# The gates' projection of a decoder step by one level of Strassen's scheme

## What was changed

A pair of column tiles (one of each gate) against all tokens is taken as a 2 x 2 block product: weights by row half and gate, tokens by row half and token half (516 each). Instead of eight block products the kernel makes seven, on sums: `t2`, `t3`, `t4` and an overwritten quarter of `xT` are sums of tokens, made once by VectorE; `s2`, `s3`, `s4` and an overwritten half of a weight tile are sums of weights, made by VectorE for every pair of tiles. Each product is 4 matmuls over 258 tokens, so a pair of tiles takes 2 x 7 products; results are combined by five additions on VectorE and two copies on ScalarE per seven products. One product goes into a slot between attention steps. The four block letters and numbers below (X1, V6, ...) name the PSUM bank and the product. The overwritten quarter of `xT` is stored to DRAM first and read back after its last use.

```diff
-        rope_tmp = ring45.rearrange("p a c -> p (a c)")[:, 0:T]
+        rope_tmp = krT
+        HT, QT = T // 2, T // 4
+        ring45_off = Z3 + 2 * 4 * T + 4 * KD * P
+        gate_st.insert(1, at(ring45_off, T))
+        t2, t3 = at(Z3, 4, HT), at(Z3 + 4 * HT, 4, HT)
+        t4_01 = at(Z1 + 7 * T, 2, HT)
+        t4 = [t4_01[:, 0, :], t4_01[:, 1, :], at(Z2 + 7 * D, HT), at(Z0 + KD * T, HT)]
+        s2 = at(ring45_off + T, 4, P)
+        s3_012, s3_3 = at(ring45_off + T + 4 * P, 3, P), at(Z0 + KD * T + HT, P)
+        s4_012, s4_3 = at(Z2 + 7 * D + HT, 3, P), at(Z0 + KD * T + HT + P, P)
+        s3 = [s3_012[:, k, :] for k in range(3)] + [s3_3]
+        s4 = [s4_012[:, k, :] for k in range(3)] + [s4_3]
...
-        PRE = 6
-        PAIR_FILLS = ((4, 3, 3, 3),) + ((3, 3, 3, 3),) * 5 + ((3, 3, 3, 0), (0, 3, 2, 3))
+        PRE = 2
+        PAIR_PRODS = (((1, 1, 1, 1),) * 5 + ((1, 1, 1, 0),) * 2 + ((0, 0, 0, 0),),) * (NPAIR - 1) + (((1, 1, 1, 1),) * 3 + ((1, 1, 1, 0),) * 4 + ((0, 1, 0, 1),),)
+        PRODS = ("X1", "V6", "Y5", "V7", "X2", "V4", "Y3")
+        NPROD = 4 * len(PRODS)
+        assert all(PRE + sum(map(sum, v)) == NPROD for v in PAIR_PRODS)
+        BANK = {"X": GB, "Y": GB + 1, "V": GB + 2}
...
+        def product(p, m):
+
+            return 6 + (NPROD + 6) * p + m
...
+        def prods_before(p, i, k):
+
+            return PRE + sum(map(sum, PAIR_PRODS[p][:i])) + sum(PAIR_PRODS[p][i][:k])
...
+            sp.wait_ge(xt_act, NT)
+            sp.dma_start(x_high, xT[:, 0:4, HT:T]).then_inc(x_kept, 16)
...
+            def operands(name, half, u, k):
+
+                w1, w2 = wring[:, 2 * half, :, :], wring[:, 2 * half + 1, :, :]
+                low, high = slice(QT * u, QT * (u + 1)), slice(HT + QT * u, HT + QT * (u + 1))
+                return {"X1": (w1[:, k, :], xT[:, k, low]), "X2": (w1[:, 4 + k, :], xT[:, 4 + k, low]),
+                        "V6": (s2[:, k, :], t2[:, k, low]), "V7": (s3[k], t3[:, k, low]), "V4": (w2[:, 4 + k, :], t4[k][:, low]),
+                        "Y5": (w2[:, k, :], xT[:, k, high]), "Y3": (s4[k], xT[:, 4 + k, high])}[name]
 
             def gate_fill(p, lo, hi):
 
                 for m in range(lo, hi):
-                    j, k = divmod(m, KD)
-                    s, b = divmod(j, 3)
-                    if m % (3 * KD) == 0:
-                        pe.wait_ge(wgate_ld[s], 16 * (p + 1))
-                    n = gate_chunk(p, j)
-                    out = next_chunk(n) if k == 0 else psum[:, GB + n % 3, 0:SP3]
-                    ins = mm(out, wring[:, s, k, :], xT[:, k, b * SP3:(b + 1) * SP3], start=(k == 0), stop=(k == KD - 1))
-                    if k == KD - 1:
-                        ins.then_inc(chunk_done, 1)
+                    turn, n = divmod(m, 7)
+                    half, u = divmod(turn, 2)
+                    name, g = PRODS[n], 2 * p + half
+                    if name == "X1":
+                        pe.wait_ge(wgate_ld[2 * half], 16 * (p + 1))
+                        pe.wait_ge(wgate_ld[2 * half + 1], 16 * (p + 1))
+                        pe.wait_ge(chunk_act, x_copies(p, turn - 1, 1) if turn else q_copies(p, 1, 2))
+                    elif name == "V6":
+                        pe.wait_ge(s_dve, S_SUMS + 2 * g + 1)
+                        if turn:
+                            pe.wait_ge(gate_dve, merges(p, turn - 1, 4))
+                    elif name == "Y5":
+                        if turn:
+                            pe.wait_ge(gate_dve, merges(p, turn - 1, 5))
+                    elif name == "V7":
+                        pe.wait_ge(gate_dve, merges(p, turn, 1))
+                    elif name == "X2":
+                        pe.wait_ge(chunk_act, x_copies(p, turn, 0))
+                    elif name == "V4":
+                        pe.wait_ge(gate_dve, merges(p, turn, 2))
+                    else:
+                        pe.wait_ge(s_dve, S_SUMS + 2 * g + 2)
+                        pe.wait_ge(gate_dve, merges(p, turn, 3))
+                    for k in range(4):
+                        held, moved = operands(name, half, u, k)
+                        ins = mm(psum[:, BANK[name[0]], 0:QT], held, moved, start=(k == 0 and name in ("X1", "V6", "Y5")),
+                                 stop=(k == 3), skip_group_check=True)
+                    ins.then_inc(chunk_done, 1)
...
             def project_q(p, hh):
 
                 pe.wait_ge(wuq_ld[hh], 48 * (p + 1))
+                if p and hh == 0:
+                    pe.wait_ge(chunk_act, x_copies(p - 1, 3, 1))
+                    pe.wait_ge(gate_dve, merges(p - 1, 3, 5))
                 for b in range(3):
-                    out = next_chunk(q_chunk(p, hh, b))
+                    if hh:
+                        pe.wait_ge(chunk_act, q_copies(p, 0, b))
                     for k in range(3):
-                        ins = mm(out, wuq[hh][:, k, :], cqT[:, k, b * SP3:(b + 1) * SP3], start=(k == 0), stop=(k == 2))
+                        ins = mm(psum[:, GB + b, 0:SP3], wuq[hh][:, k, :], cqT[:, k, b * SP3:(b + 1) * SP3], start=(k == 0), stop=(k == 2))
                     ins.then_inc(chunk_done, 1)
...
+            pe.wait_ge(x_kept, 32)
...
+                for m in range(lo, hi):
+                    turn, n = divmod(m, 7)
+                    half, u = divmod(turn, 2)
+                    d1 = gate_st[stage_of(p, half)][:, QT * u:QT * (u + 1)]
+                    if PRODS[n] == "X1":
+                        act.wait_ge(chunk_done, product(p, m) + 1)
+                        if u == 0:
+                            act.wait_ge(gate_out[stage_of(p, half)], 16 * p)
+                        nc.scalar.copy(d1, psum[:, BANK["X"], 0:QT]).then_inc(chunk_act, 1)
+                    elif PRODS[n] == "V4":
+                        act.wait_ge(chunk_done, product(p, m - 1) + 1)
+                        act.wait_ge(gate_dve, merges(p, turn, 4))
+                        nc.scalar.copy(d1, psum[:, BANK["X"], 0:QT]).then_inc(chunk_act, 1)
...
+            dve.wait_ge(x_kept, 16)
+            dve.wait_ge(proj_done, NPRE)
+            b11, b12, b21, b22 = xT[:, 0:4, 0:HT], xT[:, 0:4, HT:T], xT[:, 4:8, 0:HT], xT[:, 4:8, HT:T]
+            link(tt(t3, b22, b12, ALU.subtract))
+            link(tt(t2, t3, b11, ALU.add))
+            tt(t4_01, b21[:, 0:2, :], t2[:, 0:2, :], ALU.subtract)
+            for k in (2, 3):
+                tt(t4[k], b21[:, k, :], t2[:, k, :], ALU.subtract)
+            link(tt(b12, b12, b11, ALU.subtract))
+
+            def sums_of(g):
+
+                p, half = divmod(g, 2)
+                w1, w2 = wring[:, 2 * half, :, :], wring[:, 2 * half + 1, :, :]
+                dve.wait_ge(wgate_ld[2 * half], 16 * (p + 1))
+                dve.wait_ge(wgate_ld[2 * half + 1], 16 * (p + 1))
+                if g:
+                    dve.wait_ge(chunk_done, product((g - 1) // 2, 14 * ((g - 1) % 2) + 10) + 1)
+                tt(s3_012, w1[:, 0:3, :], w2[:, 0:3, :], ALU.subtract)
+                link(tt(s3_3, w1[:, 3, :], w2[:, 3, :], ALU.subtract))
+                link(tt(w2[:, 0:4, :], w2[:, 0:4, :], w2[:, 4:8, :], ALU.add))
+                tt(s2, w2[:, 0:4, :], w1[:, 0:4, :], ALU.subtract).then_inc(s_dve, 1)
+
+            def sum_left(g):
+
+                half = g % 2
+                w1 = wring[:, 2 * half, :, :]
+                dve.wait_ge(s_dve, S_SUMS + 2 * g + 1)
+                if g:
+                    dve.wait_ge(chunk_done, product((g - 1) // 2, 14 * ((g - 1) % 2) + 13) + 1)
+                tt(s4_012, w1[:, 4:7, :], s2[:, 0:3, :], ALU.subtract)
+                tt(s4_3, w1[:, 7, :], s2[:, 3, :], ALU.subtract).then_inc(s_dve, 1)
+
+            sums_of(0)
+            sum_left(0)
+
+            def merged(p, lo, hi):
+
+                for m in range(lo, hi):
+                    turn, n = divmod(m, 7)
+                    half, u = divmod(turn, 2)
+                    name, g = PRODS[n], 2 * p + half
+                    low, high = slice(QT * u, QT * (u + 1)), slice(HT + QT * u, HT + QT * (u + 1))
+                    d1, d2 = gate_st[stage_of(p, half)], gate_st[2]
+                    x, y, v = (psum[:, BANK[c], 0:QT] for c in "XYV")
+                    if name in ("V6", "V7", "V4", "Y3"):
+                        dve.wait_ge(chunk_done, product(p, m) + 1)
+                    if name == "V6":
+                        dve.wait_ge(chunk_act, x_copies(p, turn, 0))
+                        tt(d1[:, high], v, d1[:, low], ALU.add).then_inc(gate_dve, 1)
+                    elif name == "V7":
+                        if u == 0:
+                            dve.wait_ge(gate_out[2], 16 * g)
+                        tt(d2[:, high], v, d1[:, low], ALU.add).then_inc(gate_dve, 1)
+                        dve.wait_ge(gate_dve, merges(p, turn, 2))
+                        tt(d2[:, high], y, d2[:, high], ALU.add).then_inc(gate_dve, 1)
+                        if u == 1 and g + 1 < 2 * NPAIR:
+                            sums_of(g + 1)
```

(95 more changed lines are left out.)

## What the kernel has to compute

```python
p = x @ w_in
b_g, c_g, h, cq, ckv, kr, g_conv, g_attn = jnp.split(p, _IN_SPLITS, axis=-1)
...
m = jax.nn.sigmoid(g_conv) * y_conv + jax.nn.sigmoid(g_attn) * y_attn
return m @ w_o
```

## The kernel as it stood

| | before |
|---|---|
| median of 3 runs | 1775.27 us (1772.91 to 1775.78) |
| profiled execution | 1764.69 us, span 1762.9 us |
| TensorE matmul busy | 1696.1 us (96%) |
| TensorE weight load busy | 977.2 us (55%) |
| VectorE busy | 536.5 us (30%) |
| ScalarE busy | 357.0 us (20%) |
| gate products (L952), first and last start | 148.9 and 547.0 us |
| gate products (L952), matmul records, busy | 768, 244.9 us |

### Profiler output for the unedited kernel

One profiled execution on the slowest core, in us unless ns is written; L12 is line 12 of the kernel. 1 busy time (PEld: TensorE's weight loads), 2 busy tenths in 40 slices (PEclk: granted clock), 3 DMA queues, 4 the chain that ended last, 5 costly groups with the idle time before them and its releaser, 6 DMA issues.

```text
span 1762.9 us, 21779 instructions
## 1 busy us (share of the span) xinstructions
PE 1696.1 (96%) x9101; PEld 977.2 (55%) x9102; DVE 536.5 (30%) x1080; ACT 357.0 (20%) x690; POOL 163.1 (9%) x169
## 2 busy tenths in 40 slices
PE   7999999999999999999999999999999999999890
PEld 5556666666666666666666555554444444444340
DVE  1434242423422323232312454541112122221125
ACT  1122323223231121222121111101111111111115
POOL 1000000000001431111000000001111111111110
PEclk9999999999999999999999999989999999999995
DMA  7101111020114454332253442297999999999985
GB/s 209 50 24 40 49 36 49 25 79 30 61 49 138 162 187 172 132 132 108 70 198 108 155 158 84 94 376 279 390 369 387 383 396 385 388 388 392 382 298 201
DMA packets 103347, 335.47 MB, mean 190 GB/s; under 512 B 24346, under 2 KB 68450, under 8 KB 86868
## 3 DMA queue, kind: packets, MB, share of 16 engines
q1 hardware_dynamic: 88516, 274.11, 41.2%
q0 software_dynamic: 13568, 55.78, 9.9%
q10 hardware_dynamic: 1168, 4.23, 0.6%
HBM read 306.84 MB, written 34.45 MB: 194 GB/s over the span
## 4 chain that ended last, share of the span: by engine, by line
PE 90%; DMA 5%; DVE 2%; issue 1%; ACT 1%; POOL 0%; SPq 0%; DVEq 0%; POOLq 0%; ACTq 0%
PE psum L952 13%; PE psum L1062 9%; PE psum L1331 8%; PE psum L1336 7%; PE psum L1214 6%; PE psum L1228 5%; PE psum L1363 4%; PE psum L1357 4%; PE psum L989 4%; PE psum L877 3%; PE psum L1099 3%; PE psum L962 2%; DMA arena<-in_w_up 2%; PE psum L1007 2%; PE psum L1344 2%; PE psum L996 2%
## 5 line engine op out<-in xcount | busy, mean ns | idle before, releaser
L952 PE MATMUL psum<-arena 128*128 128x344 f32 x768 | 244.9, 456 | 0.0
L1062 PE MATMUL psum<-arena 128*128 128x344 f32 x576 | 182.3, 458 | 0.0
L952 PEld LDWEIGHTS psum<-arena 128*128 128x128 f32 x768 | 137.9, 190 | 63.8 <-issue 8.5
L1336 PE MATMUL psum<-arena 128*64 128x512 f32 x320 | 141.6, 595 | 0.7 <-ACT arena L1644 0.7
L1337 PE MATMUL psum<-arena 128*64 128x512 f32 x320 | 141.6, 595 | 0.0
L1331 PE MATMUL psum<-arena 128*128 128x512 f32 x320 | 139.8, 595 | 0.2 <-DVE arena L2213 0.2
L1062 PEld LDWEIGHTS psum<-arena 128*128 128x128 f32 x576 | 103.2, 190 | 53.0 <-issue 11.2
L1214 PE MATMUL psum<-arena 128*128 128x344 f32 x384 | 113.9, 460 | 1.1 <-ACT arena L1614 1.1
L1331 PEld LDWEIGHTS psum<-arena 128*128 128x128 f32 x320 | 60.0, 190 | 72.6 <-issue 72.1
L1228 PE MATMUL psum<-arena 128*128 128x512 f32 x224 | 99.2, 595 | 0.0
L1214 PEld LDWEIGHTS psum<-arena 128*128 128x128 f32 x384 | 74.3, 194 | 40.7 <-issue 3.7
(11 more groups left out here) (358 smaller groups left out, 2061.9 us busy)
## 6 DMA issues: line engine op xcount, KB each, us to landing
arena<-in_w_gate SPq DMA_DIRECT2D x32, 2048.0 KB, 20.3
arena<-in_w_up SPq DMA_DIRECT2D x32, 2048.0 KB, 25.9
arena<-in_w_down SPq DMA_DIRECT2D x32, 2048.0 KB, 32.1
arena<-in_w_in SPq DMA_DIRECT2D x33, 512.0 KB, 4.2
gates<-arena SPq DMA_DIRECT2D x16, 516.0 KB, 5.0
arena<-gates SPq DMA_DIRECT2D x16, 516.0 KB, 4.9
arena<-in_x_prompt SPq DMA_DIRECT2D x16, 512.0 KB, 4.2
arena<-in_w_o SPq DMA_DIRECT2D x1, 4096.0 KB, 18.3
```

The lines of the kernel that those rows point to most:

```text
L952: ins = mm(out, wring[:, s, k, :], xT[:, k, b * SP3:(b + 1) * SP3], start=(k == 0), stop=(k == KD - 1))
L1062: ins = mm(psum[:, FB + t, 0:SP3], wring[:, u, k, :], xT[:, k, t * SP3:(t + 1) * SP3], start=(k == 0), stop=(k == KD - 1))
L1336: g = mm(psum[0:64, 2, :], xgT[:, xpar, k, 0:64], wg[:, k, :], start=(k == 0), stop=(k == KD - 1))
```

## A guess before measuring

The prediction took TensorE to bound the kernel in attention. Its terms, -27.8 for the products, +6 at the start and +25.5 in attention, summed to +3.7 us, so 1779 us, with a range of 1769 to 1790.

## Measured

The edit cost 0.74% of the run time.

| | before | after |
|---|---|---|
| median of 5 runs | 1775.27 us (1772.91 to 1775.78) | 1788.14 us (1784.70 to 1791.85) |
| profiled execution | 1764.69 us, span 1762.9 | 1786.85 us, span 1785.1 |
| TensorE matmul busy | 1696.1 us | 1686.8 us |
| VectorE busy | 536.5 us | 599.9 us |
| gate products, records and busy | 768, 244.9 us | 896, 218.1 us |

The change made the kernel slower, by a factor of 1.0074 (95% interval 1.0057 to 1.0091), 12.9 us in the medians. The forecast was 1779 us; the time lies inside its range, but the loss is three and a half times the 3.7 us forecast.

The account below looks back on a forecast made before the run.

Parts of the forecast that it names:

- products, seven in place of eight: Gate products in attention: 768 old records take 222.7 us, 896 new ones 194.9, saving 27.8 us.
- wait at the start, for the sums of tokens: Before the first scores: token and first weight sums end VectorE's setup at 158.2 instead of 152.3; TensorE stalls 6 us.
- eleven waits for the right-half copy: Attention from tile 4 on: TensorE waits for product, merges, weight sums and copy; 3 x 7.7 + 2.4 = 25.5 us.
- That TensorE bounds attention, so that its work comes off one for one: Attention: TensorE busy for all of a 50 us stretch, so removed work shortens the end, unless it waits for VectorE.
- That 258 columns cost 258/344 of the old pitch, and that weight loads don't limit it: Gate matmuls: pitch falls from 0.290 to 0.2175 us; weight loads come every 0.14 us, so they don't limit it.
- The merges that it called harmless: Attention: merges other than those ahead of the right-half copy have slots of slack, so no cost was put on them.
- The other side that the forecast named: Attention: right-half copies come early enough, only the startup stall stays, 1755 to 1760 us; faster by over 0.2%: chance 0.23.
- The additions themselves: VectorE: merges about 0.43 us each; token sums, four passes of 2064 elements at 1.2 ns each, 9.9 us.

## Afterwards

### Why the prediction was right in its direction and short in its size

The main cause of the slower kernel is a queue order on VectorE. The additions that combine the products (the merges), and the sums of weights, were put ahead of a 0.3 to 0.6 us copy, that of the right half of the second head's transposed probabilities, for which TensorE's next scores wait. That cost 20.0 us in eleven waits, about 7.6 us more because the granted clock of TensorE fell to half at the three longest of them, and 1.8 us because the last matmul record ahead of each wait counts as busy for some 0.16 us after its share of the pitch. With that copy moved ahead of the additions and nothing else changed, the kernel took 1757.97 us, 30.2 less than the changed kernel and 17 less than the one before. The scheme itself saves: in a kernel with the copy moved and without the sums of tokens (its gates are not those of the reference, its matmuls are all there) the stretch of attention took 387.6 us against 414.2.

Point by point, for that stretch, forecast and measured in us:

| term | forecast | measured |
|---|---|---|
| products, seven in place of eight | -27.8 | -26.6 |
| wait at the start, for the sums of tokens | +6 | +5.1 |
| eleven waits for the right-half copy | +25.5 | +20.0 |
| clock falls that go with these waits | none | +10.4 |
| record ends ahead of twelve waits (0.16 each), the remainder | in the waits | +2.1 |
| sum | +3.7 | +11.0 |

- **That TensorE bounds attention, so that its work comes off one for one: right.** It was busy for all of 414.2 us before, and for all of 387.6 with the waits and the token sums out.
- **That 258 columns cost 258/344 of the old pitch, and that weight loads don't limit it: right.** The pitch measured is 0.217 us. The stretch gained 26.6 us and not 27.8; where the other 1.2 went is open.
- **That the first scores wait for VectorE's longer setup: right, a little oversized** (5.1 us against 6).
- **That the right-half copy comes late, and where: right in place, oversized in length.** In the first three pairs of heads the waits were 0.8 us at query tile 4, 3.5 at tile 5 and 1.75 at tile 6, against 1.2, 4.2 and 2.3 forecast, and 0.8 and 0.9 in the last pair of heads against 1.2 each. Each was priced 0.3 to 0.7 us too long, of which some 0.16 is the record end that the profile doesn't count as waiting. The merges that it called harmless brought no wait.
- **The missing term, and the step that failed: a wait of TensorE was priced at its own length.** The forecast took the work after a wait at full clock. Three waits of 3.5 us and one of 5.1 each went with 3.4 to 6.8 us at half clock, and work in that time takes twice as long: 20.9 us of it, 10.4 lost. This is what makes the change clearly slower and not a draw: 11.0 us without these 10.4 would be 0.6. The Trainium skill has it in "TensorE: Matmul & The Clock Gate", section "HAM oscillation — how this bites in real kernels": a kernel whose matmuls wait some 3 to 5 us for each transfer goes on at half clock after every wait and loses half of the throttled time. The traces here agree, with waits for VectorE in place of DMA: the same four records of scores took 3.32 us after two of the waits of 3.5 us and 1.67 without a wait. After the third they took 1.74, and the clock fell only behind them.
- **The oversized waits hid part of it.** With the 25.1 us of waits and the 2.1 of the remainder in place of 31.5, the sum with the forecast's own saving gives -0.6; the falls (10.4) and the smaller saving (1.2) take it to +11.0. So that the forecast had the right sign is in part luck: waits priced 4.3 us too long stood in for falls that it did not have.
- **The other side that the forecast named** was that the copies come early and the time is 1755 to 1760 us. The kernel as written doesn't do so, but the one with the copy moved does, at 1757.97.
- The additions themselves were priced well. "VectorE: DVE Perf Modes" in the Trainium skill, section "The TRN2 errata — SBUF-src ops pay a fixed extra latency per instruction", gives (N + 151) / 0.96 ns for a float32 addition of two tensors; an estimate by it is 426 ns for 258 columns and 2307 for 2064. The trace agrees: 427 and 2301 to 2307 ns, the former with one operand in PSUM.

### What to carry to other kernels

Work moved to an idle engine is free only if it doesn't stand ahead of something short for which the busy engine waits; engines work in program order, so look up for every new operation what follows it in its own queue. Issue what frees a buffer of the bounding engine first, and the bulk work behind it: here that was worth 30 us of 1788. And price a wait of TensorE of some 3.5 us at about one and a half to two times its length, since the clock falls with it (3.5 us of waiting and 1.7 to 3.0 of falls here). Waits of 2.5 us can already bring a fall, while those of 0.8 to 1.8 us cost only themselves.

### What the runs showed of the hardware that was not expected

- The half clock lasted 3.4 or 6.8 us, and which of the two went with when it began. Over attention in the changed kernel and in the runs with the copy moved, with the sums of tokens left out and with late copies in the kernel before there are 18 falls. The ten that began while TensorE still waited (2.4 to 4.1 us into the wait) lasted 6.8 us, the eight that began 0.7 to 1.9 us after it had resumed lasted 3.4.
- Waits of 2.5 to 2.6 us, in the kernel with late copies, were followed by a fall in four cases of five. None went with a wait of 1.75 us or less in the attention of any run.
- In the stage of cached keys VectorE and ScalarE sometimes stand still for something that the profile can't name. In the second profile of the unchanged kernel, by line from 550 to 900 us ("remote" is that releaser):

```profile
L1900 DVE COPY arena<-psum 128x512 f32<-128x512 f32 x64 | 44.2, 691 | 121.1 <-PE psum L1099 100.7 <-remote 20.1
L1568 ACT COPY arena<-psum 128x512 f32<-128x512 f32 x64 | 37.5, 585 | 152.3 <-PE psum L1099 140.4 <-remote 11.9
```

The first profile of before, the one with the short stage (319.3 us), has no such releaser in that window; all the others have it, and their stage is 8 us or more longer though no edit touched it. In the longest, 339.8 us, the same copies of VectorE (there L2047) have 38.6 us of it, and TensorE waited 11.1 us for them. That the one causes the other was not tried, and what it is stays open; a single profile per kernel would have put it down to the change.
